# A weight stream in transfers of 512 KB into a ring of twelve, in place of 1 MB into a ring of six

### What is the reference?

```python
def trunk_layer(x, lw, mlstm_fn, conv_fn):
    ...
    xn = rmsnorm(x, g_mix)
    z = xn @ w_in + b_in
    zq, zk, zv, zi, zf, zo, zu, zc, zb, zga, zgb = jnp.split(z, _split_points(), axis=-1)
    ...
    h, m_state = mlstm_fn(q, k, v, ig, lf)
    ...
    h_a = jax.nn.sigmoid(zo) * h
    conv_out, conv_state = conv_fn(zc * zu, w_conv)
    y_b = zb * conv_out
    merged = jax.nn.sigmoid(zga) * (h_a @ p_a) + jax.nn.sigmoid(zgb) * (y_b @ p_b)
    x = x + merged @ w_o
    u = jax.nn.relu(rmsnorm(x, g_ffn) @ w_up)
    x = x + (u * u) @ w_down
    return x, m_state, conv_state
```

### What was edited?

Each transfer carries one step (128 rows of 4 KB) and not two (128 rows of 8 KB). The ring has twelve slots of 512 KB, so it holds the same 6 MB. A slot is loaded again when VectorE has finished its one step. The special form for the last three chunks goes, since every transfer is now of that size. The two steps of each core's own state (`c_own`) become two transfers, and the three loads of `x_all` stand behind transfers 8, 10 and 12 of the new count. A `kv_w` chunk takes one 512 KB slot and is as large as before.

```diff
-CHUNK = 2
+CHUNK = 1
...
 STATE_CHUNK = START[ID["v"]] // CHUNK
+NSTATE = DB // CHUNK
...
-LAST = 3
-RING = 6
+RING = 12
 WR = 4
...
-        last_landed = [sem(f"second_step_landed{c}") for c in range(LAST)]
...
-        X_ALL_AFTER = [4, 5, 6]
+        X_ALL_AFTER = [8, 10, 12]
...
                 to = raw[:, n % RING].rearrange("p c n -> p (c n)")
-                if n >= len(CHUNKS) - LAST:
-
-                    for k in range(CHUNK):
-                        sp.dma_start(raw[:, n % RING, k], w_stream[c - 1][:, SW * k:SW * (k + 1)]) \
-                          .then_inc(last_landed[n - len(CHUNKS)] if k == CHUNK - 1 else landed[n % RING], 16)
-                elif kind == "w":
-                    src = c_own if c == STATE_CHUNK else w_stream[c - (c > STATE_CHUNK)]
+                if kind == "w":
+                    at = c - STATE_CHUNK
+                    src = c_own[:, SW * at:SW * (at + 1)] if at in range(NSTATE) else w_stream[c - (at > 0) * NSTATE]
                     sp.dma_start(to, src).then_inc(landed[n % RING], 16)
...
             def split(g):
                 n = CHUNK_OF[("w", g // CHUNK)]
-                if g % CHUNK == 0:
-                    act.wait_ge(landed[n % RING], 16 * (n // RING + 1))
-                elif n >= len(CHUNKS) - LAST:
-                    act.wait_ge(last_landed[n - len(CHUNKS)], 16)
+                act.wait_ge(landed[n % RING], 16 * (n // RING + 1))
...
-    w_stream = np.empty((NSTEP // CHUNK - 1, P, CHUNK, SW), np.float32)
+    w_stream = np.empty((NSTEP // CHUNK - NSTATE, P, CHUNK, SW), np.float32)
```

More of the change, by code:

```diff
@@ L1527 @@
             w_stream[g // CHUNK, :, g % CHUNK] = weights[w][r0 + P * k:r0 + P * (k + 1), c0:c0 + SW]
-    w_stream = w_stream.reshape(NSTEP // CHUNK - 1, P, CHUNK * SW)
+    w_stream = w_stream.reshape(NSTEP // CHUNK - NSTATE, P, CHUNK * SW)
     prompt = np.concatenate([np.asarray(meta_tokens), np.asarray(x_prompt)[0]], axis=0)
```

### What did one profiled run look like?

How to read it: one execution, slowest core, us unless ns; L and a number is a source line. 1 busy time by engine, 2 the same in 40 slices (tenths; PEclk the granted TensorE clock), 3 DMA queues, 4 the chain that set the end, 5 groups by cost and what they waited for, 6 DMA issues and landing times.

```text
span 830.4 us, 11725 instructions; the slowest of 8 cores (823.9 to 830.4 us)
## 1 busy us (share of the span) xinstructions
PE 701.5 (84%) x3042; PEld 421.6 (51%) x3042; DVE 658.2 (79%) x681; ACT 561.7 (68%) x626; POOL 78.6 (9%) x85
## 2 busy tenths in 40 slices
PE   2678999998999998987889999889698777887775
PEld 1344766554666785654454545546464333453433
DVE  2569998887889999987886877778687777787775
ACT  3578777774767767666676766668576666666664
POOL 1001005002000123010000101110421000000000
PEclk9969999996999999898999999999899999989998
DMA  8999999999899999999999999999999999999993
GB/s 264 297 347 335 339 333 338 344 343 306 268 331 322 330 349 337 340 333 345 342 340 326 349 344 337 331 350 341 320 298 347 337 346 331 352 331 346 342 328 127
DMA packets 39035, 271.29 MB, mean 327 GB/s; under 512 B 4465, under 2 KB 4753, under 8 KB 6854
## 3 DMA queue, kind: packets, MB, share of 16 engines
q1 hardware_dynamic: 38024, 267.70, 95.3%
q0 software_dynamic: 480, 2.35, 0.8%
q10 hardware_dynamic: 472, 0.51, 0.3%
HBM read 268.98 MB, written 1.55 MB: 326 GB/s over the span
## 4 chain that ended last, share of the span: by engine, by line
DMA 37%; PE 34%; DVE 12%; ACT 7%; issue 7%; POOL 1%; ACTq 0%; DVEq 0%; SPq 0%; POOLq 0%
DMA raw<-in_w_stream 36%; PE ps L1204 33%; DVE w_low L814 10%; ACT w_high L566 6%; DMA vecs<-in_vecs 1%; POOL v_by_sequence L518 1%; PE ps L1306 1%; POOL u_sq L509 0%; ACT x_all_T L599 0%; DVE z_c L1032 0%; ACT L702 0%; ACT L620 0%; DVE strip_rows L833 0%; POOL u_high_low L511 0%; DVEq L813 0%
## 5 line engine op out<-in xcount | busy, mean ns | idle before, releaser
L814 DVE TENSOR_TENSOR w_low<-raw,w_high 128x1024 fp32r<-128x1024 f32 x499 | 601.0, 1241 | 142.8 <-ACT w_high L566 137.3
L566 ACT ACTIVATE w_high<-raw 128x1024 fp32r<-128x1024 f32 x497 | 501.7, 1051 | 200.4 <-DMA raw<-in_w_stream 114.6
L1204 PE MATMUL ps<-w_high,x_own_high_low 128*84 128x512 f32 x544 | 193.1, 438 | 23.6 <-ACT w_high L566 22.1
L1204 PE MATMUL ps<-w_low,x_own_high_low 128*84 128x512 f32 x544 | 183.8, 421 | 18.3 <-DVE w_low L814 17.4
L1204 PEld LDWEIGHTS ps<-w_low,x_own_high_low 128*84 128x84 f32 x544 | 81.3, 161 | 87.0 <-issue 58.6
L1204 PEld LDWEIGHTS ps<-w_high,x_own_high_low 128*84 128x84 f32 x544 | 81.1, 162 | 76.5 <-issue 53.5
L1204 PE MATMUL ps<-w_low,u_high_low 128*84 128x512 f32 x256 | 86.7, 420 | 32.2 <-DVE w_low L814 31.8
L1204 PE MATMUL ps<-w_high,u_high_low 128*84 128x512 f32 x256 | 84.1, 410 | 7.3 <-ACT w_high L566 6.9
L1204 PEld LDWEIGHTS ps<-w_low,u_high_low 128*84 128x84 f32 x256 | 34.0, 155 | 82.5 <-issue 79.8
L1204 PEld LDWEIGHTS ps<-consts,strip_rows 84*128 84x128 f32 (+1 forms) x544 | 66.9, 194 | 5.2 <-issue 1.3
L1204 PE MATMUL ps<-consts,strip_rows 84*128 84x42 f32 (+1 forms) x544 | 65.0, 280 | 0.9 <-ACT strip_rows L582 0.9
(11 more groups left out here) (253 smaller groups left out, 436.9 us busy)
## 6 DMA issues: line engine op xcount, KB each, us to landing
raw<-in_w_stream SPq DMA_DIRECT2D x245, 1024.0 KB, 12.9
raw<-in_kv_w SPq DMA_DIRECT2D x8, 384.0 KB, 12.4
raw<-in_w_stream SPq DMA_DIRECT2D x6, 512.0 KB, 13.0
x_tok<-in_x_all SPq DMA_DIRECT2D x2, 1024.0 KB, 26.2
C_state<-in_c_state POOLq DMA_DIRECT2D x1, 1032.0 KB, 12.5
c_sample_out<-C_state POOLq DMA_DIRECT2D x1, 1032.0 KB, 13.8
raw<-in_c_own SPq DMA_DIRECT2D x1, 1024.0 KB, 8.2
x_tok<-in_x_all SPq DMA_DIRECT2D x1, 640.0 KB, 22.9
```

Source lines behind the costliest of these rows:

```text
L566: a.activation(wh[:, g % WR], raw[:, n % RING, g % CHUNK], ACT.Copy).then_inc(high_done, 1)
L814: v.tensor_tensor(wl[:, g % WR, c], raw[:, n % RING, g % CHUNK, c], wh[:, g % WR, c].bitcast(F32), ALU.subtract).then_inc(low_done, 1)
L1204: return nc.tensor.matmul(out, lhsT, rhs, start=start, stop=stop, skip_group_check=True)
```

### What were the times without the change?

| What | Value |
|---|---|
| median of three runs | 834.35 us |
| time of the profiled execution | 832.03 us |
| span of its slowest core (core 3) | 830.4 us |
| spans of the 8 cores | 823.9 to 830.4 us |
| granted TensorE clock, by core | 0.946 to 0.962 |
| PE / DVE / ACT busy, share of the span | 84% / 79% / 68% |
| bytes moved by core 3's DMA engines | 271.29 MB, mean 327 GB/s |
| chain that ended last: DMA / PE / DVE / ACT | 37% / 34% / 12% / 7% |

### What was expected?

The prediction took the stream of weights to bound the kernel. With smaller rows neutral, 1 us won by the finer grain and nothing from the earlier first landing or the tail, 834.4 - 1 = 833.4 us, range 826 to 844 us.

### Did it help?

The edit cost 1.4% of the run time.

The changed kernel takes 844.56 us (median of 4, 843.77 to 846.28) beside 833.53 us for the kernel before (832.49 to 834.38). The ratio is 1.0137, 95% interval 1.012 to 1.0154. It is slower by 11.0 us. The profiled execution took 844.14 us; its slowest core, core 7, spans 842.6 us.

A forecast was written before the change was run, and what follows sets the result against it.

The forecast's parts named there:

- no change as the likeliest case: Whole kernel: time within 0.2% of before, chance 0.36; faster by over 0.2% had 0.34, slower 0.30.
- the stream of weights sets the time: Whole kernel: weights' queue busy for 95.3% of 16 engines' span, so time follows the rate that 4 KB rows reach.
- The smaller rows are neutral: Weight stream: 4 KB rows keep the 335 GB/s of 8 KB rows, read from the last six transfers; no time change.
- the very dip on core 3: Last six transfers, about 806 to 816 us: rate falls to 254 and 238 GB/s, then rises to 385 to 426.
- The strongest way to the other side: Steady state: more packets and transfer ends cost 1.5% of rate, 12 us, to 846 us; slower by over 0.2%: 0.30.
- The gain of the finer grain: Between 200 and 300 us, engines 6 us idle: slots freed after each step win 1 us.
- the half megabyte: Weights' queue: up to this much more queued as slots free after each step, 1.5 us at 335 GB/s.
- the earlier first landing: Start of kernel: first step lands up to 1.5 us sooner, worth nothing since later transfers wait for the stream.
- The tail: After the last landing: stays as before, since the last steps already come singly.

### Why was the prediction wrong?

I predicted 833.4 us, in a range of 826 to 844, with no change as the likeliest case. The measured time was 844.56 us, 11.0 us slower.

**The main cause is the size of the rows.** The same bytes come in nearly twice as many packets, one packet for each row, and take longer. With only the rows cut from 8 KB to 4 KB, transfers and ring untouched, the kernel took 851.07 us in place of 833.64; with rows of 2 KB it took 884.55 us. That is 8.9 and 8.6 ns for each packet that an engine handles more. The rate between 300 and 700 us, as the mean of the eight cores, fell from 337.1 to 330.4 GB/s with 4 KB rows alone, and to 330.8 with the whole change.

**That the stream of weights sets the time** was right. By the rates of the eight cores, the changed kernel had moved 262.9 MB by 800 us where the kernel before had moved 266.7. The 3.8 MB between them take 11.5 us at 331 GB/s, the measured difference within half a microsecond.

**"The smaller rows are neutral" is the step that failed.** I read it from the last six transfers before the change, which had rows of 4 KB already: I took the last ten microseconds of the stream on core 3 as 335 GB/s, the rate of the 8 KB rows. What the runs showed in its place is a loss of 2% of the rate, 337.1 to 330.4 GB/s, and with rows of 4 KB alone 17.4 us. Three things were wrong with my reading. The sum was off: 3.35 MB are eleven slices of 1 us, and the ten from 806 to 816 us hold 3.31 MB, 331 GB/s. Ten microseconds are too few for an effect of 2%: neighbouring stretches of the kernel before differ by more (329 GB/s from 780 to 790 us on core 0, and 306 from 790 to 800). And the end of the stream is no steady state. The queue was running out in these ten microseconds (DMA share 0.91), and the rate of a core swings by far more than 2%. Cores 0 and 1 of the kernel before, 804 to 808 us:

```profile
804.00:808.00 4.00, 3.16 (x12) 1.70 (x12) 3.69 (x4) 3.00 (x3) 0.00 (x0) 1.00 1.04 413
...
804.00:808.00 4.00, 3.32 (x13) 1.58 (x11) 2.84 (x3) 2.77 (x3) 0.00 (x0) 1.00 0.96 246
```

Core 0 runs at 413 GB/s while core 1 has 246, together 659; between 780 and 790 us they had 329 and 341, together 670. Cores 2 and 3, 806 to 808 us and 812 to 814 us:

```profile
806.00:808.00 2.00, 1.38 (x5) 0.85 (x6) 2.00 (x3) 1.72 (x3) 0.00 (x0) 1.00 1.07 412
812.00:814.00 2.00, 1.86 (x8) 0.99 (x7) 1.94 (x2) 1.83 (x3) 0.00 (x0) 1.00 0.06 20
...
806.00:808.00 2.00, 2.00 (x8) 0.88 (x6) 1.31 (x2) 1.77 (x2) 0.00 (x0) 1.00 0.96 246
812.00:814.00 2.00, 2.00 (x8) 0.86 (x8) 2.00 (x3) 1.67 (x3) 0.00 (x0) 1.00 1.02 418
```

This is the very dip on core 3 that I read: at 246 GB/s it stands beside 412 on core 2, and core 3 has 418 when core 2's stream has ended. So core 3's rise to 426 GB/s, which I set against its dip, is no proof that 4 KB rows are cheap when all eight cores stream. The Trainium skill, "HBM Reference", section "Specifications (TRN2)", states that two cores share the bandwidth of a memory domain and that one alone gets more than its half; these pairs would fit that. It isn't shown, though: each core's time counts from its own first instruction, and core 5 dips too (245 GB/s from 798 to 802 us) while core 4 stands at 317.

Near its end the changed kernel, whose rows are 4 KB throughout, slows as well, but otherwise: both cores of a pair fall at once, and neither rises. Cores 0 and 1, 814 to 818 us:

```profile
814.00:818.00 4.00, 2.85 (x11) 1.32 (x10) 3.56 (x3) 2.71 (x3) 0.00 (x0) 1.00 0.94 288
...
814.00:818.00 4.00, 3.31 (x13) 1.72 (x12) 3.35 (x4) 2.50 (x3) 0.00 (x0) 1.00 0.95 286
```

Why cores slow down near the end of a stream stays open in both kernels. The strongest way to the other side that I had named, a loss of 1.5% in steady state and 846 us, came out nearly as measured. But that is partly luck: it was argued from that same dip, it had no gain set against the loss, and its second half, that the ends of transfers cost time too, isn't borne out. With 4 KB rows and each 1 MB transfer split into two, the kernel took 1.0179 times the time of the kernel before, and without the split 1.0218 times.

**The gain of the finer grain was mis-sized.** I allowed 1 us, for half a megabyte more in the queue, in the stretch between 200 and 300 us, where the DMA engines idled 6 us on core 3 and 4.9 us on the mean of the cores. The place was right. There the mean share rose from 0.951 to 0.989, which is 3.8 us of idle time gone. The bytes moved there rose by 0.7 MB, 2.2 us, net of the smaller packets. Set against the kernel with 4 KB rows and the old grain, the full change has moved 1.7 MB more by 800 us, 5.1 us at 331 GB/s; part of that may be TensorE's clock, which was granted at 0.941 there and 0.958 here between 200 and 300 us. Set against a kernel with the very packets of the changed one, but a start and a release only after every second step, the gain is smaller: 1.0137 beside 1.0179 times the time before, 3.5 us, and the two intervals overlap. The two terms make the result: about 16.5 us lost with the smaller rows (5.5 MB between the kernel before and the one with 4 KB rows alone), about 5 us given back, 11 us net. I had taken the half megabyte as the whole effect. A step also starts before the second of its pair has landed, and with that alone added the kernel took 1.015 times the time before; its interval overlaps both others, so how the gain divides stays open.

**The head and the tail.** I counted nothing for the earlier first landing, and nothing shows a gain: over the first 100 us the mean rate was 322.2 GB/s before and 313.2 after. The tail stayed, as I had said: the last packets of the weights come some 14 us before the end of the span in both kernels (before 817 of 830.4 us on core 3, after 829 of 842.6 us on core 7).

What stays open is also where in the path from memory the time of a packet arises, and whether it is the number of the packets or their closer spacing in memory. Single cores with 4 KB rows reached 412 to 418 GB/s near the end of the kernel before, so the 331 GB/s of steady state aren't the ceiling of a core's engines with such rows. Whether the cost arises in the engines or in what the cores share wasn't tried.

### What carries over to other kernels?

Where the stream of a DMA-bound kernel is cut finer, look at the length of its rows before the number of its transfers: here each added packet of an engine made the kernel 8.6 to 8.9 ns longer, so halving 8 KB rows cost 2%, and splitting transfers at the same row length cost nothing that could be told from the spread of the runs. A finer ring is a gain of its own where the stream runs dry (some 4 of 100 us here), and would be best had without shorter rows; that combination wasn't run. To cost a change of 2% in a rate, compare stretches of hundreds of microseconds over all cores; a few microseconds at the end of a stream, where the rate of a core swings (413 GB/s on one and 246 on its neighbour), prove nothing.

### What did the hardware show that I hadn't expected?

- Splitting each 1 MB transfer by partitions, two of 64 rows of 8 KB, took the kernel from 833.64 to 1148.77 us: the rate fell to 242 GB/s on core 3 with the engines fully busy and the data packets as large as before. The reason wasn't tried.
- All cores of the changed kernel but core 5 drop to between 279 and 300 GB/s at 814 to 818 us, just after the loader has issued its last transfer (813.1 us on core 7) and with a share of 0.94 to 1.01. A transfer's rate near the end of its queue isn't the rate in its middle.
- Between 200 and 300 us, where TensorE is over 96% busy, a core's DMA rate goes with its granted clock: in the changed kernel 329 to 339 GB/s at 0.97, and 313 at 0.92.
